# Differential attention scores as three products of high and low parts

## The diff under test

After the rotated sum, ScalarE copies QK into a rounded QK_hi, and VectorE subtracts that from QK into QK_lo. QK_hi lies where QKs lay and QK_lo where QK lies. The scores are three products for each half of a head (high by high, low queries by high keys, high queries by low keys), and the two halves alternate within each product. The scores of tile 0 wait for the low part.

```diff
+        QK_lo, QK_hi = stack(x_off, h_off, [("QK_lo", [P, 2, T], F32R), ("QK_hi", [P, 2, T], F32R)])
...
-        A_rope = steps("att_rope", ["cqk", "sqk", "radd"])
+        A_rope = steps("att_rope", ["cqk", "sqk", "radd", "low"])
+        A_high = steps("att_rope_high", ["high"])
...
             def att_scores(it, q):
                 k0, kn = SEQ_OF[q]
                 if q == 0:
-                    pe.wait_ge(A_rope.sem, A_rope.at(it, "radd"))
+                    pe.wait_ge(A_rope.sem, A_rope.at(it, "low"))
...
-                for m in range(2):
-                    rows_ = slice(m * DA_DH, (m + 1) * DA_DH)
-                    ins = mm(ps[:, AB[m], 0:kn], QK[rows_, 0, q * P:(q + 1) * P], QK[rows_, 1, k0:k0 + kn], start=True, stop=True)
+                for i, (x, y) in enumerate(PASSES):
+                    for m in range(2):
+                        rows_ = slice(m * DA_DH, (m + 1) * DA_DH)
+                        ins = mm(ps[:, AB[m], 0:kn], (QK_hi, QK_lo)[y][rows_, 0, q * P:(q + 1) * P], (QK_hi, QK_lo)[x][rows_, 1, k0:k0 + kn],
+                                 start=(i == 0), stop=(i == 2))
                 ins.then_inc(*A_pe.step(f"sc{q}"))
...
+            def att_rope_low(it):
+                done(A_high, it, "high")
+                v.tensor_tensor(QK_lo[:], QK[:], QK_hi[:].bitcast(F32), ALU.subtract).then_inc(*A_rope.step("low"))
...
                 if following:
                     gla_keys(it + 1)
+                    att_rope_low(it + 1)
                 side(TAIL + 1)
...
                 gla_keys(L * NH)
                 low(unit(L, DENSE))
+                att_rope_low(L * NH)
                 for h in range(NH):
                     mixers(L, h)
...
+            def att_rope_high(it):
+                done(A_rope, it, "radd")
+                a(QK_hi[:], QK[:], ACT.Copy).then_inc(*A_high.step("high"))
...
                 side_out(TAIL + 2)
                 if following:
+                    att_rope_high(it + 1)
                     merge_keys(it + 1, 0)
...
                     dense_out(u, 1)
+                att_rope_high(L * NH)
                 merge_keys(L * NH, 0)
                 for h in range(NH):
                     mixers(L, h)
```

## The program it belongs to

```python
q = apply_rope(q, cos, sin) * (DA_DH ** -0.5)     # [B, 4 heads, 2 halves, L, 64]
k = apply_rope(k, cos, sin)
def block(q_blk):                                  # 128 queries
    s = jnp.einsum('bhmqd,bhmkd->bhmqk', q_blk, k).astype(jnp.float32)
    p = jax.nn.softmax(s, axis=-1)
    a = p[:, :, 0] - lam * p[:, :, 1]
    return jnp.einsum('bhqk,bhkv->bhqv', a.astype(v.dtype), v)
```

## The kernel as it stood

| | us |
|---|---|
| median of 3 runs | 2528.56 |
| lowest, highest | 2527.02, 2529.72 |
| span of the profiled execution | 2527.1 |
| TensorE busy | 2494.0 (99%) |
| TensorE weight loads busy | 2225.3 (88%) |
| VectorE busy | 1698.0 (67%) |
| ScalarE busy | 1196.1 (47%) |
| GpSimd busy | 218.8 (9%) |
| mean granted clock of TensorE | 0.998 of full |

### Its profile

One profiled execution on the slowest core, in us unless ns is written; L12 is line 12 of the kernel. 1 busy time (PEld: TensorE's weight loads), 2 busy tenths in 40 slices (PEclk: granted clock), 3 DMA queues, 4 the chain that ended last, 5 costly groups with the idle time before them and its releaser, 6 DMA issues.

```text
span 2527.1 us, 40959 instructions
## 1 busy us (share of the span) xinstructions
PE 2494.0 (99%) x16826; PEld 2225.3 (88%) x16826; DVE 1698.0 (67%) x2290; ACT 1196.1 (47%) x1832; POOL 218.8 (9%) x236
## 2 busy tenths in 40 slices
PE   9999999999999999999999999999999999999998
PEld 8888888888899999788888888888888999997886
DVE  4276574344789899878443765743547799998784
ACT  4354453332455655456434544533433555564563
POOL 0011210000200000003110202200002000000031
PEclk9999999999999999999999999999999999999999
DMA  6543433344313233833245434433443233347421
GB/s 205 169 122 126 132 122 108 122 161 167 100 59 97 74 101 114 292 104 130 86 144 161 134 126 122 138 108 125 138 165 100 70 86 90 99 133 267 154 88 59
DMA packets 286809, 322.00 MB, mean 127 GB/s; under 512 B 9760, under 2 KB 217248, under 8 KB 286624
## 3 DMA queue, kind: packets, MB, share of 16 engines
q1 hardware_dynamic: 212192, 162.29, 21.4%
q10 hardware_dynamic: 74432, 157.09, 17.9%
HBM read 254.08 MB, written 65.27 MB: 126 GB/s over the span
## 4 chain that ended last, share of the span: by engine, by line
PE 91%; DVE 4%; ACT 2%; issue 2%; POOL 0%; DMA 0%; SPq 0%; ACTq 0%; POOLq 0%; DVEq 0%
PE ps L989 27%; PE ps L765 21%; PE ps L1161 12%; PE ps L723 5%; PE ps L1267 4%; PE ps L971 4%; PE ps L737 2%; PE ps L1101 2%; PE ps L1127 2%; PE ps L941 2%; PE ps L1247 1%; PE ps L960 1%; PE ps L823 1%; PE ps L883 1%; PE ps L920 1%
## 5 line engine op out<-in xcount | busy, mean ns | idle before, releaser
L989 PE MATMUL ps<-hT_hi,whi 128*128 128x256 f32 (+1 forms) x1280 | 332.6, 342 | 4.9 <-ACT gst L2149 3.5
L1345 DVE TENSOR_TENSOR wlo<-raw,whi 128x2048 fp32r<-128x2048 f32 x77 | 177.7, 2308 | 226.7 <-ACT whi L2042 226.7
L989 PE MATMUL ps<-hT_hi,wlo 128*128 128x256 f32 (+1 forms) x1280 | 327.8, 338 | 0.0
L989 PE MATMUL ps<-hT_lo,whi 128*128 128x256 f32 (+1 forms) x1280 | 327.8, 338 | 0.0
L989 PEld LDWEIGHTS ps<-hT_lo,whi 128*128 128x128 f32 x1280 | 240.8, 188 | 28.8
L989 PEld LDWEIGHTS ps<-hT_hi,whi 128*128 128x128 f32 x1280 | 235.3, 188 | 34.0 <-ACT gst L2149 4.6
L989 PEld LDWEIGHTS ps<-hT_hi,wlo 128*128 128x128 f32 x1280 | 240.6, 188 | 27.3
L765 PE MATMUL ps<-hT_hi,whi 128*128 128x384 f32 x608 | 204.1, 336 | 0.9 <-ACT U L2572 0.6
L765 PE MATMUL ps<-hT_lo,whi 128*128 128x384 f32 x608 | 203.2, 334 | 0.0
L765 PE MATMUL ps<-hT_hi,wlo 128*128 128x384 f32 x608 | 203.1, 334 | 0.0
L1748 DVE TENSOR_TENSOR wlo<-raw,whi 128x1024 fp32r<-128x1024 f32 (+1 forms) x154 | 165.5, 1074 | 42.0 <-ACT whi L2557 42.0
(11 more groups left out here) (289 smaller groups left out, 5843.8 us busy)
## 6 DMA issues: line engine op xcount, KB each, us to landing
raw<-w_up_dram SPq DMA_DIRECT2D x88, 512.0 KB
raw<-w_in_dram SPq DMA_DIRECT2D x64, 512.0 KB
raw<-w_down_dram SPq DMA_DIRECT2D x60, 512.0 KB, 4.4
raw<-w_in_dram SPq DMA_DIRECT2D x16, 1024.0 KB
zT<-hn ACTq DMA_DIRECT2D x40, 384.0 KB, 3.1
zT<-gst ACTq DMA_DIRECT2D x40, 384.0 KB, 2.6
GT<-zT ACTq DMA_DIRECT2D x16, 768.0 KB, 5.5
pD<-CG ACTq DMA_DIRECT2D x26, 384.0 KB, 2.3
```

Source lines behind the costliest of these rows:

```text
L989: ins = mm(ps[:, bank, 0:tn], W[y][:, w[3], w0:w0 + P], hT[x][:, k, t0:t0 + tn], start=(k == 0 and i == 0), stop=(k == KD - 1 and i == 2))
L1345: v.tensor_tensor(wlo[:, g, :], raw[:, s, :], whi[:, g, :].bitcast(F32), ALU.subtract)\
```

## Expected

The prediction took TensorE to bound the kernel, busy for 99% of the span. From 2528.6 us it took off 7.8 for shorter scores and added 9.5 for idle TensorE at two layer starts: about 2530 us, range 2523 to 2543.

## Measured

Run time stayed within half a per cent, up by 0.26%.

| | before | changed |
|---|---|---|
| median, us | 2528.11 (8 runs) | 2533.82 (8 runs) |
| lowest to highest, us | 2525.65 to 2529.72 | 2532.40 to 2536.72 |
| ratio to before, 95% interval | | 1.0026 [1.0016, 1.0035] |
| span of the profiled execution, us | 2527.1 | 2530.6 |
| TensorE busy, us | 2494.0 | 2490.2 |

The account below looks back on a forecast made before the run.

Parts of the forecast that it names:

- TensorE sets the time and only its slots and gaps count: Whole kernel: TensorE is busy for 99% of the span, so only its time for scores and any gap opening in it count.
- The wait at the layers' start: First scores of each layer: they wait for both parts, made behind the dense unit's last copy; 4.7 us of idle TensorE.
- 4.7 us of idle TensorE, in two layers 9.5 us: Starts of both layers: TensorE's idle wait for the high and low parts, added to the time as 9.5 us.
- Three products replace four passes and a query tile with 512 keys gives back 0.21 us: Scores: 32 tiles with 512 keys save 0.21 us each, 16 with 256 at most 0.11; 7 to 8.5 us.
- the halves of a head still overlap: Scores: the two halves of a head run side by side on TensorE as before, the condition for saving 7 to 8.5 us.
- The fear behind it: Scores: halves don't overlap, six products stand in line, adding 17 us, ending near 2555 us; slower by over 0.2% had 0.32.

## Review

### Why the prediction's time held and its likeliest class narrowly missed

The main cause of the measured outcome: two gaps of TensorE, one at the first scores of each layer, because the high part of queries and keys is copied only behind ScalarE's last copies of the dense unit and the low part is subtracted after that. With the three products and every added copy kept, and only the call that makes the high part moved ahead of those last copies, the kernel took 2519.85 us, 0.27% under the kernel before measured alongside (2526.40); as changed it took 2533.82, 0.26% over the kernel before measured alongside that (2528.11). With the gaps kept and the scores plain again it took 2539.25, 0.53% over 2526.40.

The forecast was about 2530 us with 2523 to 2543 as range, "no difference that counts", with 0.32 for slower by over 0.2%. The time lies in the range. The class thought likeliest, within 0.2%, missed narrowly: the kernel is slower by 0.26%, with an interval of 0.16 to 0.35% that holds the 0.2% too.

- That TensorE sets the time and only its slots and gaps count: held. Each of the eight heads got a copy of 1.49 us on ScalarE and a subtraction of 1.76 us on VectorE (11 us and 14 us more busy time in all), and they cost nothing that can be seen where they came ahead of need.
- The wait at the layers' start, worked out as 1.38 + 1.44 + 1.76 + 0.15 = 4.7 us: held (4.73 us in one layer, 4.69 in the other; the high part took 1.48, not 1.44). No row had shown the 0.15 us for handing over; from the end of the subtraction to the first score it was 0.15.
- The step that failed is taking that wait for the cost of the gap ("4.7 us of idle TensorE, in two layers 9.5 us"). The term left out the slow clock behind the wait. A gap cost 6.0 us: behind it the granted clock stood at 0.50 for about 3.3 us, and the first pairs of projection matmuls lasted 1.01 and 0.84 us, not 0.61 and 0.51. Two gaps made 12.0 us in the profiled execution, 2.5 more than forecast, and 12.9 and 13.3 in the profiled executions of two variants with the same waits. The Trainium skill, TensorE: Matmul & The Clock Gate, section "What's actually happening", says that half clock is the idle state and that activity lifts it; the windows here agree, 0.50 after the gap and 0.99 from 130.0 us on.
- "Three products replace four passes and a query tile with 512 keys gives back 0.21 us": mis-sized. A slot (from a tile's first score to the next line's matmul) with 512 keys shrank from 1.06 to 0.90 us, 0.16 less; one with 256 keys from 0.63 to 0.55, 0.08. The sum is 6.4 us, not 7.8. The second product starts 0.34 us after the first, though the third starts 0.23 after the second: three products have 0.26 us around their 0.64 of columns, four passes had 0.21 around 0.85. Why three products have more around them wasn't tried. The Trainium skill, FP8 and Floating Point Precision, section "TensorE Precision Notes", has a true 32-bit matmul go through the array in four passes; the trace before agrees, if the two halves run side by side: 256 more keys cost 0.43 us, four times 256 columns at 2.4 GHz.
- That the halves of a head still overlap: held (0.90 us for six products that would take 1.28 in line). The fear behind it, that without turns they would stand in line, was wrong: with one half written after the other the kernel took 2533.10 us, ratio 1.0027 to the kernel before, where the changed kernel has 1.0026.

Both missed terms point the same way: 2530 + 2.5 + 1.4 = 2534 us, against 2533.8 measured. That it fits so closely is in part luck, as a gap's cost differed from one trace to the next.

### What to carry to other kernels

When a value gets one more step between its maker and TensorE, look up, in each engine's fixed order, what stands ahead of that step at the one place where there is no slack; here one call moved ahead of another was worth 13 us, twice what the whole idea saves. Price a gap of TensorE of several microseconds with the slow clock behind it, not by its length: here 6.0 to 6.8 us for 4.7. And copies on engines that wait anyway are free only where their result is needed late.

### What the runs showed of the hardware that was not expected

- Matmuls on rows 0 to 63 and rows 64 to 127 overlapped even where three products of the first half, summed in one place, stood ahead of the second half's first one in the program: the slot took 0.91 us for 512 keys, as when the halves alternate (0.90), where passing in order with overlap of neighbours alone would take five times 0.213, 1.07 us, before anything around it. In the trace both halves' first products start ahead of both second ones. The Trainium skill, TensorE: Matmul & The Clock Gate, section "The mechanism", holds that matmuls start and end strictly in program order; the slot length and the rows of the run with the halves in turn disagree with that for two row groups, and the measurement decides.
- The same wait did not have one price. In the kernel with plain scores TensorE waited 4.73 us too, but its clock fell within the gap and came back later. Its windows of TensorE:

```profile
124.00:124.50 0.50, 0.00 (x0) 1.00 1.17 349
124.50:125.00 0.50, 0.00 (x0) 0.52 1.06 413
...
130.00:130.70 0.70, 0.70 (x3) 0.50 0.00 0
130.70:131.50 0.80, 0.80 (x5) 0.60 0.00 0
131.50:132.50 1.00, 1.00 (x8) 1.00 0.00 0
```

There the sixth pair of projection matmuls behind the gap started at 131.72, where it stood at 124.85 before; with the dense unit 0.10 us later this gap cost 6.8 us, not 6.0. In the kernel with the halves in turn the clock was at 0.50 from 125.0 to 131.6 as well, and the gap cost 6.8 us again. Their gaps in the second layer cost 6.1 and 6.5 us. Why the clock came back earlier in one than in the other wasn't tried.
- A shorter wait was followed by the slow clock too. In the trace of the kernel before, TensorE stood for 2.11 us up to 1037.29, and the granted clock was 0.50 from 1038 to 1040; the matmuls of 512 columns there started 0.43 us apart, not 0.23.
